# Cross-attention over a memory: the weaved order of 85 steps replaced by one that is spelled out

## The diff under test

The list of 85 steps is no longer computed by `weave` from shares, but written as a string that `spelled` unfolds ("9m2a" is nine steps of the main stream and two of stream 0). The conditions between the streams stay as they were.

```diff
-        cross_order = weave(
-            {"main": (0, 1, 32 + 9), "cross0": (0.209, 0.629, 11), "cross1": (0.357, 0.895, 11), "cross2": (0.58, 0.94, 11), "cross3": (0.745, 1.09, 11)},
-            {**{(f"cross{s}", 0): (("main", 8 * s + 8),) for s in range(4)}, **{(f"cross{s}", 8): ((f"cross{s - 1}", 11),) for s in range(1, 4)},
-             ("main", 32): (("cross2", 11),)})
+        cross_names = {"m": "main", "a": "cross0", "b": "cross1", "c": "cross2", "d": "cross3"}
+        cross_needs = {**{(f"cross{s}", 0): (("main", 8 * s + 8),) for s in range(4)}, **{(f"cross{s}", 8): ((f"cross{s - 1}", 11),) for s in range(1, 4)},
+             ("main", 32): (("cross2", 11),)}
+        cross_order = spelled(
+            "9m2a2ma3ma2mabmbambamb4mambamb3camba2mbmcmcm2b3cbmc3d2c2mdmd3m3dm2dmdm",
+            cross_names, cross_needs)
```

## The computation

```python
def memory_cross_attention(h, mem, mem_g, wq, wk, wv, wo):
    m = rms_norm(mem, mem_g)
    q = (h @ wq).reshape(bsz, seq, XA_HEADS, XA_HEAD_DIM)
    k = (m @ wk).reshape(bsz, MEM_TOKENS, XA_HEADS, XA_HEAD_DIM)
    v = (m @ wv).reshape(bsz, MEM_TOKENS, XA_HEADS, XA_HEAD_DIM)
    s = jnp.einsum("bqhd,bkhd->bhqk", q, k) * (XA_HEAD_DIM ** -0.5)
    pr = jax.nn.softmax(s, axis=-1)
    o = jnp.einsum("bhqk,bkhd->bqhd", pr, v).reshape(bsz, seq, D_MODEL)
    return o @ wo
```

## The kernel as it stood

| | before |
|---|---|
| median of 3 runs | 1669.53 us |
| lowest, highest | 1668.92, 1670.25 us |
| the profiled execution's own time | 1669.18 us |
| its span in the profile | 1667.4 us |
| busy: PE, PE weight loads | 1656.0 us (99%), 1328.1 us (80%) |
| busy: DVE, ACT, POOL | 879.5, 665.0, 143.8 us |
| mean granted TensorE clock | 0.999 |

### One profiled run, no edit

One profiled execution on the slowest core, in us unless ns is written; L12 is line 12 of the kernel. 1 busy time (PEld: TensorE's weight loads), 2 busy tenths in 40 slices (PEclk: granted clock), 3 DMA queues, 4 the chain that ended last, 5 costly groups with the idle time before them and its releaser, 6 DMA issues.

```text
span 1667.4 us, 19086 instructions
## 1 busy us (share of the span) xinstructions
PE 1656.0 (99%) x7764; PEld 1328.1 (80%) x7764; DVE 879.5 (53%) x1161; ACT 665.0 (40%) x974; POOL 143.8 (9%) x162
## 2 busy tenths in 40 slices
PE   9999999999999999999999999999999999999999
PEld 7888877888888778888888887777667888888887
DVE  5447655545554354444443336757645677777321
ACT  5344334333553243322323335246584544444211
POOL 0000001211210011000000220212101100000000
PEclk9999999999999999999999999999999999999999
DMA  7222232232453122332333232422203233323331
GB/s 258 94 78 87 76 101 76 76 101 89 164 164 127 39 76 91 99 100 90 101 101 99 90 107 93 161 72 64 76 26 134 85 97 101 100 90 101 101 96 56
DMA packets 47462, 164.26 MB, mean 99 GB/s; under 512 B 5056, under 2 KB 5184, under 8 KB 47056
## 3 DMA queue, kind: packets, MB, share of 16 engines
q1 hardware_dynamic: 46192, 158.88, 29.5%
q0 software_dynamic: 896, 3.70, 0.7%
q10 hardware_dynamic: 288, 0.48, 0.1%
HBM read 158.81 MB, written 4.23 MB: 98 GB/s over the span
## 4 chain that ended last, share of the span: by engine, by line
PE 96%; DVE 2%; ACT 1%; issue 0%; DMA 0%; POOL 0%; SPq 0%; DVEq 0%; ACTq 0%; POOLq 0%
PE pst L388 95%; PE pst L553 1%; PE pst L836 0%; DMA raw<-wst 0%; DVE XL L1594 0%; DVE WL L1582 0%; ACT Sx L955 0%; ACT L960 0%; DVE qx L1814 0%; POOL acc L2293 0%; ACT WH L955 0%; DVE ML L1590 0%; PE pst L677 0%; DVE X L1799 0%; PE pst L627 0%
## 5 line engine op out<-in xcount | busy, mean ns | idle before, releaser
L388 PE MATMUL pst<-XH,WH 128*128 128x512 f32 x1320 | 527.6, 400 | 0.0
L388 PE MATMUL pst<-XH,WL 128*128 128x512 f32 x1320 | 514.6, 390 | 0.0
L388 PE MATMUL pst<-XL,WH 128*128 128x512 f32 x1320 | 514.0, 389 | 0.0
L1582 DVE TENSOR_TENSOR WL<-raw,WH 128x1024 fp32r<-128x1024 f32 x276 | 341.9, 1240 | 315.0 <-ACT WH L955 314.4
L955 ACT ACTIVATE WH<-raw 128x1024 fp32r<-128x1024 f32 (+1 forms) x278 | 291.3, 1049 | 364.1 <-PE pst L388 358.3
L388 PEld LDWEIGHTS pst<-XH,WH 128*128 128x128 f32 x1320 | 247.8, 188 | 63.4 <-issue 13.3
L388 PEld LDWEIGHTS pst<-XH,WL 128*128 128x128 f32 x1320 | 247.7, 188 | 52.6
L388 PEld LDWEIGHTS pst<-XL,WH 128*128 128x128 f32 x1320 | 248.0, 188 | 52.2 <-issue 3.4
L388 PE MATMUL pst<-HH,WH 128*128 128x512 f32 x352 | 136.9, 389 | 0.0
L388 PE MATMUL pst<-HL,WH 128*128 128x512 f32 x352 | 136.9, 389 | 0.0
L388 PE MATMUL pst<-HH,WL 128*128 128x512 f32 x352 | 136.9, 389 | 0.0
(11 more groups left out here) (254 smaller groups left out, 1787.3 us busy)
## 6 DMA issues: line engine op xcount, KB each, us to landing
raw<-wst SPq DMA_DIRECT2D x276, 512.0 KB, 3.5
X<-xT SPq DMA_DIRECT2D x7, 512.0 KB, 7.7
xs<-X SPq DMA_DIRECT2D x1, 2048.0 KB, 9.2
nC<-cd POOLq DMA_DIRECT2D x4, 512.0 KB, 7.7
X<-xs SPq DMA_DIRECT2D x2, 1024.0 KB, 5.5
outT<-X SPq DMA_DIRECT2D x8, 256.0 KB, 4.5
qx<-memT SPq DMA_DIRECT2D x1, 1024.0 KB, 4.8
gt<-cd POOLq DMA_DIRECT2D x1, 1024.0 KB, 4.9
```

The source lines that it names most:

```text
L388: return nc.tensor.matmul(out, lhs, rhs, start=start, stop=stop)
L1582: vec.tensor_tensor(WL[:, i % NHL, :], raw[:, i % NRAW, :], WH[:, i % NHL, :].bitcast(F32), ALU.subtract).then_inc(wl, 1)
```

## On the chip

The edit hardly moved the run time (-0.17%).

| | before | after |
|---|---|---|
| median of 20 runs | 1668.62 us | 1665.72 us |
| lowest, highest | 1668.01, 1670.25 us | 1665.36, 1667.89 us |
| span of the profiled execution | 1667.4 us | 1666.1 us |
| from the first matmul of the queries to the first of the feed-forward | 121.29 us | 118.79 us |
| reported idle time of TensorE in it | 1.80 us | none |

The ratio of after to before is 0.9983, 95% interval 0.9977 to 0.9989: 0.17% faster, about 2.8 us, with 1.8 to 3.8 us inside the interval. The runs of one kernel spread over 2.2 us before and 2.5 us after, nearly as much as the gain; fastest run against fastest run the gain is 1668.01 - 1665.36 = 2.65 us.

A forecast was written before the change was run, and what follows sets the result against it. The prediction took TensorE to bound the reordered stretch, idle only in three waits of together 1.80 us. Its sum was 1669.53 - 1.80 + 0.2 = 1667.9 us, range 1666.6 to 1669.9 us.

The forecast's parts named there:

- That TensorE bounds the stage, and that the three waits would go without new ones: Between about 512 and 602 us TensorE is the bound; its three waits, together 1.80 us, go and no new ones come.
- the shortest gaps between scores and transposes: In the new order these gaps are three main steps, 4.2 us, covering a softmax of 2.33 us, near 3 us.
- 1.80 us is all that it can win: In the reordered stretch, no instruction is added or removed, so the gain is at most TensorE's idle 1.80 us.
- More alternations may cost a little, an estimate of 0.2 us: In the reordered stretch, more alternations between projection and attention matmuls were estimated to cost 0.2 us.
- The start of the sum: Time of the whole kernel before the change, 1669.53 us, from which the forecast gain was subtracted.
- The way to the other side: Exponentials or scalings late behind weight splits in ScalarE's and VectorE's queues; one microsecond at four gaps gives 1671.7 us.

## Looking back

### Why the gain was larger than forecast

**The cause of the measured outcome.** Three short waits of TensorE in the attention to the memory are gone: 0.78 us before the scores of the last head (stream 3), for VectorE's scaling of the query tile just finished; 0.30 us before a product of the third head (stream 2), for ScalarE's copy of its probabilities; 0.72 us before the last pieces of the output projection (wo_xa), for VectorE's low half of stream 3. Together they were worth their reported idle time and about 0.23 us more for each: 2.50 us off a stage of 121.29 us. With the old first part of the order and the new last part the stage was just as short (118.76 us, against 118.79 with the whole change); with the new first part and the old last part it was as long as before (121.29 us). So in this stage the spelled order gains only in what it does after step 30 of the main stream: the first scores of stream 3 behind a product of stream 2, a step of projection matmuls between the last transposes of stream 2 and the product that uses their copies, two such steps behind the last products.

**That TensorE bounds the stage, and that the three waits would go without new ones: right.** Its reported idle time in the stage was 0.78 + 0.30 + 0.72 us and is now zero. One reading on the way was not right: the shortest gaps between scores and transposes, where the softmax runs (2.33 us, near 3 us with its small operations), were said to be three main steps, of six projection matmuls or 1.39 us each. Stream 2 has a gap with one main step and stream 3 one with two. Products of other streams fill them: in the trace VectorE's last scaling ended 1.8 us before the transposes in the first gap and 1.45 us before them in the second, so no wait came.

**"1.80 us is all that it can win": this step failed.** The sum took the idle time that the profile reports as the price of a wait. The profile starts it at the drawn end of the last matmul; in a running stream, where matmuls drawn 0.39 to 0.40 us long start 0.23 us apart, the next one would have started about 0.17 us before that end, and behind a wait the next start follows after 0.33 us and not 0.23. With only the wait of 0.72 us put back the stage grew by 0.98 us; with all three put back (1.80 us reported) by 2.50 us; with eight waits of another kind, for copies of probabilities (5.5 us reported), by 7.35 us, 0.23 us more for each. Three times 0.23 is the 0.7 us missing from 1.80. The Trainium skill says in "Perfetto Trace Analysis", section "Tensor Engine Instruction (MATMUL, LD_WEIGHTS)", that the end of a TensorE instruction is calculated by the profiler and not observed. No run here shows how the ends are obtained. The Trainium skill also says in "TensorE: Matmul & The Clock Gate", section "Step-by-step: what each phase is for", that the drain of one matmul overlaps the fill of the next in a stream, and that a lone one cannot hide it. The trace agrees: matmuls drawn 0.39 us long start 0.23 us apart.

**"More alternations may cost a little, an estimate of 0.2 us": too much.** No measured number stood behind this term. Counted in the orders, TensorE turns from projection matmuls to attention matmuls 12 times in the order before, 13 times with the new first part and the old last part, 15 times with the parts the other way round and 16 times after. Between the first two the stage keeps its 121.29 us, between the last two it goes from 118.76 to 118.79 us: a turn costs 0 to 0.03 us, the four that the change adds about 0.1 us at most. Each of these lengths comes from a single trace. The order with eight waits put back has ten turns; at 0.03 us a turn this would change its 0.23 us for each wait by 0.02 us. Taken together the stage was forecast 1.6 us shorter and became 2.50 us shorter.

**The start of the sum: this failed too.** It was taken from a median of three runs, 1669.53 us; over 20 runs before measured 1668.62 us. This 0.9 us moves the forecast time, not the gain. It took both errors to leave the range of 1666.6 to 1669.9 us: 1669.53 - 2.50 = 1667.0 us, and with the forecast gain from the right start 1668.62 - 1.6 = 1667.0 us, both inside. With both put right the sum is 1668.62 - 2.50 = 1666.1 us. The measured 1665.72 us is another 0.4 us lower, less than the interval (1.8 to 3.8 us of gain) resolves; the medians mix runs with and without the loss of about 1.2 us that the last section describes, and fastest against fastest the gain is 2.65 us.

**The way to the other side**, late exponentials or scalings behind the weight splits, did not come: no such wait is in the stage after.

### What to carry to other kernels

Price a wait of TensorE by the distance of matmul starts across it, less the distance in the undisturbed stream, and add the slower start behind it: here that was 0.23 to 0.26 us above the reported idle time of a wait, 34 to 39% more over the waits of each comparison (7.35 us for 5.5, 0.98 for 0.72, 2.50 for 1.80). In a stage where TensorE is the bound, look for the steps that wait for another engine and put one or two steps of independent matmuls ahead of them; rearranging the rest, where nothing waited, was worth nothing here. Take the start of a forecast of a few tenths of a per cent from more than three runs.

### What the runs showed of the hardware that was not expected

In the second block VectorE and GpSimd start operations that read SBUF within 0.04 us of each other, and in the last of several such places which of the two is drawn out changes the time by about 1.2 us. The timeline at that place, before and then after (start, length, instruction):

```profile
1300.89 0.75 DVE L1594 SCALAR_TENSOR_TENSOR XL<-X,colsb,XH 128x512 fp32r<-128x512 f32 x1
1300.92 1.86 POOL L2293 TENSOR_TENSOR acc<-acc,misc 128x512 f32<-128x512 f32 x1 [3.58 <-ACT misc L955]
```

```profile
1298.37 1.87 DVE L1596 SCALAR_TENSOR_TENSOR XL<-X,colsb,XH 128x512 fp32r<-128x512 f32 x1
1298.40 1.29 POOL L2295 TENSOR_TENSOR acc<-acc,misc 128x512 f32<-128x512 f32 x1 [4.15 <-ACT misc L957]
...
1306.92 0.50 PE L390 MATMUL pst<-XH,WH 128*128 128x512 f32 x1 [0.63 <-DVE XL L1596]
```

Before, VectorE takes 0.75 us and GpSimd 1.86; after, GpSimd takes 1.29 us and VectorE 1.87, ending 0.55 us behind it. In the second case the low halves of the input (XL) come late and TensorE waits at 1306.92 us (0.63 us reported, and 0.27 us for GpSimd soon after): the matmuls of after were 2.57 us ahead of those of before at 1243 us and are 1.41 us ahead at 1308 us. The execution with the old first and new last part (1666.92 us) and the one with one wait put back (1667.79 us) show the same stretched 1.87 us and the same 0.63 us, and are 1.3 and 1.2 us longer than the fastest run of their kernels. The one with the new first and old last part (1668.22 us) and the one with eight waits (1673.18 us) show neither, and are 1.2 us shorter than the median of theirs. The kernel after the change has VectorE's operation stretched in the pair before this one as well, at 1292.92 us, with no wait of TensorE until 1306.92 us. In all six traces VectorE's operation starts first by the profile, by 0.03 to 0.04 us, so what decides the turn was not found, nor whether the order of the 85 steps changes how often it falls either way. The Trainium skill says in "SBUF — State Buffer", section "SBUF: two separate sides", that VectorE and GpSimd share a pair of ports by an exclusive lock: the operation that comes first holds it to its end and the other is blocked. The trace agrees in that one of the two is stretched, by 0.6 to 1.1 us, and never both; by the recorded starts it is not always the one that came second, since in the kernel after the change VectorE starts first and is itself the one stretched.
